# A hybrid decoder step on one core: the tokens of every weight product split 512 and 64 instead of into two equal halves

## The chip, the core and the metric

The kernel runs on one core of a Trainium2 chip. The metric is device time in microseconds from launch to end. TensorE (PE) multiplies matrices: it loads up to 128 columns of a stationary operand (a row of its own in the trace, on "PEld") and then streams the columns of a moving operand past it, with the result in PSUM. VectorE (DVE), ScalarE (ACT) and GpSimd (POOL) work element by element; SyncE (SP) here only issues DMAs.

## What is computed

One decoder layer runs over 592 tokens: 16 meta tokens, 512 prompt tokens and 64 sample tokens (8 sequences of 8). Cut to the products that matter here:

```python
z = x @ w_in                                   # (592, 2048) @ (2048, 5376)
ret_o = retention(...); swa_o = attention(...) # small products, per head
h = LN(ALPHA * x + concat(ret_o, swa_o) @ w_out)              # (576, 2048) @ (2048, 2048)
f = (silu(h @ w_ffn_gate) * (h @ w_ffn_up)) @ w_ffn_down      # 2048 -> 5632 -> 2048
y = LN(ALPHA * h + f)
```

After the keys and values the meta tokens are dropped: `T` is 592 tokens, `TL` 576. All inputs and outputs are float32.

## The kernel before

The activations lie transposed in SBUF, features on the 128 partitions and tokens along the free dimension. A weight comes in pieces of 512 x 128 (four blocks of 128 x 128, `KP = 4`), and each block is the stationary operand. Precision is kept by splitting: every weight block is rounded to `wh` (ACT, line 1014) with the rest in `wl` (DVE, line 1331, or POOL), every activation to `xh` and `xl` (`hh`/`hl`, `mh`/`ml` and `fh`/`fl` further on), and each product is three: `wh*xh`, `wh*xl` and `wl*xh`. These split tiles have the type float32r; everything else on TensorE (transposes, retention, attention, column sums, all into the PSUM tile `A`) has plain float32.

The weight products write the PSUM tile `G`, shaped 128 x 2 x 2 x 512: two buffers `par`, each of two banks of 512 float32. One product of a weight block takes two matmuls, `n = 0` and `n = 1`, one for each bank, with the same stationary block: `NT = 296` tokens each when the meta tokens are included, `NL = 288` each without them. The trace has a weight load of its own for each of the two.

The order on each engine is written by hand and kept by semaphores. `piece` does `w_in` (line 551), `out_piece` does `w_out` (line 591), lines 972 and 566 do the gate and up products, `down` does `w_down` (line 577). Between the pieces of `w_in` and `w_out` stand small products of retention and attention, so that these hide behind weight products. `piece_lo` tells PE that a weight piece is split; `piece_used` tells the others that its product is done; `g_free` gives a buffer of `G` back once ACT or DVE has read it, all 576 or 592 tokens in one instruction (through `gt` and `gl`, two runs of 296 or 288).

Of the kernel before, what the change touches and what calls it, by code (L numbers as in the profile page):

```python
# [9 lines left out]
ALU = mybir.AluOpType  # L10
ACT = mybir.ActivationFunctionType
# [16 lines left out]
T = TP + TS  # L28
# [120 lines left out]
def hymba_step_kernel(nc, I, O):  # L149
# [10 lines left out]
    with ExitStack() as ctx:  # L160
# [117 lines left out]
        A = ctx.enter_context(nc.psum_tensor("A", [P, 4, 512], F32))  # L278

        def gt(par):  # L280
            return G[:, par, :, 0:NT]

        def gl(par):
            return G[:, par, :, 0:NL]

        def halves(ap):
            return ap.rearrange("p (h t) -> p h t", h=2)
# [248 lines left out]
        def _(pe):  # L536
            def piece(b, q, par, use, hi, lo, first=False, ks=(0, KP), t0=0):


                nt = NT if t0 == 0 else NL  # L540
                if ks[0] == 0:
                    pe.wait_ge(piece_lo, b * 4 + (q + 5))
                    if q == 0 and not first:
                        pe.wait_ge(g_free[par], use)
                if first:
                    pe.wait_ge(x_lo, KP * q + ks[1])
                for k in range(*ks):
                    kk = KP * q + k
                    for w, x, one in ((wh, hi, kk == 0), (wh, lo, False), (wl, hi, False)):
                        for n in range(2):  # L550
                            mm = pe.matmul(G[:, par, n, 0:nt], w[:, q, k, :], x[:, kk, t0 + n * nt:t0 + (n + 1) * nt],  # L551
                                           start=one, stop=(kk == KT - 1 and w is wl))
                if ks[1] == KP:
                    mm.then_inc(piece_used, 1)

            def ffn_tile(b, par, use):

                for q in range(SLOTS):
                    pe.wait_ge(piece_lo, b * 4 + (q + 5))
                    if q == 0:  # L560
                        pe.wait_ge(g_free[par], use)
                    for k in range(KP):
                        kk = KP * q + k
                        for w, x, one in ((wh, hh, kk == 0), (wh, hl, False), (wl, hh, False)):
                            for n in range(2):
                                mm = pe.matmul(G[:, par, n, 0:NL], w[:, q, k, :], x[:, kk, n * NL:(n + 1) * NL],  # L566
                                               start=one, stop=(kk == KT - 1 and w is wl))
                    mm.then_inc(piece_used, 1)

            def down(b, gs, use, qs_=range(SLOTS)):  # L570
                for q in qs_:
                    pe.wait_ge(piece_lo, b * 4 + (q + 5))
                    pe.wait_ge(g_free[q % 2], use + q // 2)
                    for k in range(KP):
                        for w, x, one in ((wh, fh, k == 0), (wh, fl, False), (wl, fh, False)):
                            for n in range(2):
                                mm = pe.matmul(G[:, q % 2, n, 0:NL], w[:, q, k, :], x[:, gs, k, n * NL:(n + 1) * NL],  # L577
                                               start=one, stop=(k == KP - 1 and w is wl))
                    mm.then_inc(piece_used, 1)

            def out_piece(b, q, use, half, ks=(0, KP)):

                if ks[0] == 0:
                    pe.wait_ge(piece_lo, b * 4 + (q + 5))
                    if q % 2 == 0:
                        pe.wait_ge(g_free[q // 2], use)
                for k in range(*ks):
                    kk = half * (KT // 2) + q % 2 * KP + k
                    for w, x, one in ((wh, mh, q % 2 == 0 and k == 0), (wh, ml, False), (wl, mh, False)):
                        for n in range(2):  # L590
                            mm = pe.matmul(G[:, q // 2, n, 0:NL], w[:, q, k, :], x[:, kk, M0 + n * NL:M0 + (n + 1) * NL],  # L591
                                           start=one, stop=(q % 2 == 1 and k == KP - 1 and w is wl))
                if ks[1] == KP:
                    mm.then_inc(piece_used, 1)
# [365 lines left out]
            for p in range(2 * SLOTS):  # L960
                pe.wait_ge(piece_lo, B_FFN * 4 + (p + 5))
                if p < 2:
                    pe.wait_ge(g_free[p], U_FFN)
                if p:
                    pe.wait_ge(h_lo, KP * (p // 2) + KP)
                for k in range(KP):
                    kk = KP * (p // 2) + k
                    if p == 0:
                        pe.wait_ge(h_lo, k + 1)
                    for w, x, one in ((wh, hh, kk == 0), (wh, hl, False), (wl, hh, False)):  # L970
                        for n in range(2):
                            mm = pe.matmul(G[:, p % 2, n, 0:NL], w[:, p % SLOTS, k, :], x[:, kk, n * NL:(n + 1) * NL],
                                           start=one, stop=(kk == KT - 1 and w is wl))
                mm.then_inc(piece_used, 1)
            gate_up(B_FFN, U_FFN, 1)
# [30 lines left out]
        def _(act):  # L1006
# [34 lines left out]

            def copy_tile(b, par, dst, t0=0):
                act.wait_ge(piece_used, b * 4 + 4)
                return act.copy(halves(dst[:, t0:T]), gt(par) if t0 == 0 else gl(par))

            def tokens_first(h, i):
                t0, n = CHUNKS[i]
# [41 lines left out]
            def prompt(h):  # L1089
                act.wait_ge(head_in, h * 16 + 16)  # L1090
                for t in range(8):
                    b = h * RET_BLOCKS + 6 + t // 4
                    hi(b + 1, t % 4)
                    if t % 4 == 3:
                        act.wait_ge(piece_used, b * 4 + 4)
                        act.activation(halves(gate[:, t // 4, M0:T]), gl(t // 4), ACT.Silu).then_inc(g_free[t // 4], 1)
                    if 2 <= t:
                        tokens_first(h, t - 2)
                    if 4 <= t:
                        root(h, t - 3)  # L1100
# [170 lines left out]
            def gate_up(b0, gs, u0, m0=0):  # L1271
                with act.Fori(m0, KP) as m:
                    b = m * 2 + b0
                    his(b + 1, range(3))
                    act.wait_ge(piece_used, b * 4 + 4)
                    act.activation(halves(sg[:, :]), gl(0), ACT.Silu).then_inc(g_free[0], 1)
                    hi(b + 1, 3)
                    his(b + 2, range(3))
                    act.wait_ge(g_free[1], m + (u0 + 1))
                    act.copy(fh[:, gs, bass.ds(m, 1), :], fu[:, :].rearrange("p (o t) -> p o t", o=1)).then_inc(f_hi, 1)  # L1280
                    hi(b + 2, 3)
# [3 lines left out]
                    his(r + (b0 + 1), range(4))  # L1285

            act.wait_ge(piece_used, B_FFN * 4 + 7)
            act.activation(halves(sg[:, :]), gl(0), ACT.Silu).then_inc(g_free[0], 1)
            act.wait_ge(g_free[1], U_FFN + 1)
            act.copy(fh[:, 0, 0, :], fu[:, :]).then_inc(f_hi, 1)  # L1290
            hi(B_FFN + 2, 3)
# [33 lines left out]
        def _(dve):  # L1325
# [215 lines left out]
            def residual(p):  # L1541

                if p % 2:
                    r = p // 2
                    dve.wait_ge(piece_used, B_OUT * 4 + (p + 1))
                    c.link(dve.tensor_tensor(yb[:, r, :], f32(xh[:, r, M0:T]), f32(xl[:, r, M0:T]), ALU.add))
                    dve.scalar_tensor_tensor(out=halves(yb[:, r, :]), in0=halves(yb[:, r, :]), scalar=ALPHA, in1=gl(r % 2),
                                             op0=ALU.mult, op1=ALU.add).then_inc(g_free[r % 2], 1)

            def ret_lo(p):  # L1550
# [77 lines left out]
            def complete(b, q, r):  # L1628

                dve.wait_ge(shifted, r + 1)  # L1630
                dve.wait_ge(piece_used, b * 4 + (q + 1))
                y = yb[:, bass.ds(r, 1), :].rearrange("p o (h t) -> p (o h) t", h=2)
                dve.tensor_tensor(y, y, gl(q // 2), ALU.add).then_inc(g_free[q // 2], 1)

            b = B_OUT + KT // 2
# [45 lines left out]
            def gate_up(b0, gs, u0, m0, first=0):  # L1681
                with dve.Fori(first, KP) as m:
# [2 lines left out]
                    los(b + 2, range(3))  # L1685
                    dve.wait_ge(g_free[0], m + (u0 + 1))
                    dve.wait_ge(piece_used, b * 4 + 8)
                    dve.tensor_tensor(halves(fu[:, :]), gl(1), halves(sg[:, :]), ALU.mult).then_inc(g_free[1], 1)
                    lo(b + 2, 3)
                    dve.wait_ge(f_hi, m + m0 + 1)  # L1690
                    dve.tensor_tensor(fl[:, gs, bass.ds(m, 1), :], fu[:, :].rearrange("p (o t) -> p o t", o=1),
# [1 line left out]

            def add(b, q, r):
                dve.wait_ge(piece_used, b * 4 + (q + 1))
                y = yb[:, r, :].rearrange("p o (h t) -> p (o h) t", h=2)
                return dve.tensor_tensor(y, y, gl(q % 2), ALU.add)  # L1697

            def downs(b0):
# [5 lines left out]

            dve.wait_ge(g_free[0], U_FFN + 1)
            dve.wait_ge(piece_used, B_FFN * 4 + 8)
            dve.tensor_tensor(halves(fu[:, :]), gl(1), halves(sg[:, :]), ALU.mult).then_inc(g_free[1], 1)
            lo(B_FFN + 2, 3)
            dve.wait_ge(f_hi, 1)  # L1710
            dve.tensor_tensor(fl[:, 0, 0, :], fu[:, :], f32(fh[:, 0, 0, :]), ALU.subtract).then_inc(f_lo, 1)
# [253 lines left out]
```

## Time and profile before

| what | value |
|---|---|
| time, median of 2 runs | 2858.84 us (2856.83 and 2860.84) |
| span of the profiled execution (first to last instruction) | 2812.3 us |
| left outside the span, against the median | 46.5 us |
| PE busy | 2695.9 us, 96% of the span, 19929 matmuls |
| DVE / ACT / POOL busy | 1127.6 / 745.6 / 362.5 us |
| mean granted TensorE clock | 0.978 |

The whole time of the profiled execution is not listed beside its span; the median of the two runs stands in for it, and what the span leaves of it counts as fixed. A busy PE is not one at its peak: the ends of matmuls are modelled and overlap, so durations of single matmuls are no prices. The spacing of their starts is: in the chain that ended last, a row "x384" gives the time that 384 matmuls took one after the other. A granted clock of 1.00 is 2.4 GHz, 0.50 is 1.2 GHz.

### The profile page before, as it was taken

To read this page: it belongs to the slowest core of one execution; us is meant where nothing else is said; L and a number is where in the kernel's file an instruction comes from. 1 tells how busy PE (TensorE), PEld (TensorE's weight loads), DVE (VectorE), ACT (ScalarE), POOL (GpSimd) and SP (SyncE) were. 2 spreads that over 40 slices of the span, in tenths; PEclk is the share of its full clock that TensorE was granted. 3 is DMA by queue.
4 is the path that set the end of the run, shared out by engine and by line. 5 is a ranking of instruction groups with operands and counts; after the bars stand their busy time and mean duration, and the time that the engine had idled before them with its cause. 6 is when DMAs were issued, how large, how long until landed. Compare 5 with 4: busy or idle time off the path is not lost.

```text
span 2812.3 us, 52158 instructions
## 1 busy us (share of the span) xinstructions
PE 2695.9 (96%) x19929; PEld 2618.7 (93%) x19929; DVE 1127.6 (40%) x1885; ACT 745.6 (27%) x1384; POOL 362.5 (13%) x318
## 2 busy tenths in 40 slices
PE   6999999999999996999999999999999999999993
PEld 5999999998778896999999999999999999999993
DVE  6334343434665457323333232323232323333346
ACT  4222222223443224322222222222222222222223
POOL 4102020202442178100000000000000000000002
PEclk9999999999999997999999999999999999999997
DMA  5324132322222221222222222222222222222231
GB/s 158 88 62 122 58 119 60 121 70 84 57 55 75 66 82 38 86 83 86 86 83 86 82 86 82 85 83 85 82 86 84 84 84 84 86 82 84 84 112 68
DMA packets 411228, 235.25 MB, mean 84 GB/s; under 512 B 14848, under 2 KB 404432, under 8 KB 409696
## 3 DMA queue, kind: packets, MB, share of 16 engines
q1 hardware_dynamic: 401936, 204.00, 25.1%
q0 software_dynamic: 8512, 25.08, 2.8%
q10 hardware_dynamic: 688, 4.85, 0.5%
q8 instruction: 69, 1.13, 0.2%
q14 instruction: 23, 0.19, 0.0%
HBM read 218.99 MB, written 15.34 MB: 83 GB/s over the span
## 4 chain that ended last, share of the span: by engine, by line
PE 90%; DVE 5%; ACT 2%; POOL 1%; issue 1%; DMA 1%; ACTq 0%; DVEq 0%; POOLq 0%
PE G L566 38%; PE G L577 20%; PE G L551 18%; PE G L591 7%; PE A L684 2%; PE A L704 1%; ACT lg L1142 1%; DVE ln_t L1669 1%; PE A L655 1%; DVE yo L1749 1%; DVE hl L1665 1%; DMA xin<-in_meta_tokens 1%; PE A L651 1%; POOL xl L1764 0%; PE A L756 0%
## 5 line engine op out<-in xcount | busy, mean ns | idle before, releaser
L1331 DVE TENSOR_TENSOR wl<-raw,wh 128x512 fp32r<-128x512 f32 x728 | 531.8, 732 | 1180.8 <-ACT wh L1014 1180.5
L1014 ACT CAST wh<-raw 128x512 fp32r<-128x512 f32 x760 | 470.5, 619 | 1472.8 <-PE G L566 571.5
L566 PE MATMUL G<-hh,wh 128*128 128x288 f32 x2752 | 579.2, 292 | 0.0
L566 PE MATMUL G<-hl,wh 128*128 128x288 f32 x2752 | 579.2, 292 | 0.0
L566 PE MATMUL G<-hh,wl 128*128 128x288 f32 x2752 | 579.2, 292 | 0.0
L566 PEld LDWEIGHTS G<-hh,wh 128*128 128x128 f32 x2752 | 437.4, 187 | 0.0
L566 PEld LDWEIGHTS G<-hl,wh 128*128 128x128 f32 x2752 | 437.4, 187 | 0.0
L566 PEld LDWEIGHTS G<-hh,wl 128*128 128x128 f32 x2752 | 437.4, 187 | 0.0
L551 PE MATMUL G<-xh,wh 128*128 128x288 f32 (+1 forms) x1344 | 308.3, 311 | 5.6 <-issue 4.1
L577 PE MATMUL G<-fh,wh 128*128 128x288 f32 x1408 | 297.1, 292 | 0.0
L577 PE MATMUL G<-fh,wl 128*128 128x288 f32 x1408 | 296.6, 292 | 0.0
L577 PE MATMUL G<-fl,wh 128*128 128x288 f32 x1408 | 296.5, 292 | 0.0
L551 PE MATMUL G<-xl,wh 128*128 128x288 f32 (+1 forms) x1344 | 293.5, 300 | 0.0
L551 PE MATMUL G<-xh,wl 128*128 128x288 f32 (+1 forms) x1344 | 292.0, 299 | 0.0
L1697 DVE TENSOR_TENSOR yb<-yb,G 128x576 f32 (+1 forms) x176 | 132.7, 754 | 291.3 <-PE G L577 291.3
L551 PEld LDWEIGHTS G<-xh,wh 128*128 128x128 f32 x1344 | 218.5, 192 | 28.7 <-issue 25.3
L577 PEld LDWEIGHTS G<-fh,wl 128*128 128x128 f32 x1408 | 223.8, 187 | 0.0
L577 PEld LDWEIGHTS G<-fl,wh 128*128 128x128 f32 x1408 | 223.8, 187 | 0.0
L577 PEld LDWEIGHTS G<-fh,wh 128*128 128x128 f32 x1408 | 223.7, 187 | 0.0
L551 PEld LDWEIGHTS G<-xl,wh 128*128 128x128 f32 x1344 | 220.4, 191 | 0.0
L551 PEld LDWEIGHTS G<-xh,wl 128*128 128x128 f32 x1344 | 220.0, 191 | 0.0
L1935 POOL DMA_DIRECT2D g_row<-in_ln_ffn_g x1 | 0.6, 608 | 1574.1 <-PE G L577 1574.1
(251 smaller groups left out, 2371.2 us busy)
## 6 DMA issues: line engine op xcount, KB each, us to landing
raw<-in_w_ffn_gate SPq DMA_DIRECT2D x176, 256.0 KB, 2.9
raw<-in_w_ffn_up SPq DMA_DIRECT2D x176, 256.0 KB, 2.9
raw<-in_w_ffn_down SPq DMA_DIRECT2D x176, 256.0 KB, 2.7
raw<-in_w_in SPq DMA_DIRECT2D x168, 256.0 KB, 2.9
raw<-in_w_out SPq DMA_DIRECT2D x64, 256.0 KB, 2.7
states<-in_state_ret POOLq DMA_DIRECT2D x32, 256.0 KB, 4.7
out_ret_s<-states POOLq DMA_DIRECT2D x32, 256.0 KB, 2.6
xin<-in_x_prompt ACTq DMA_DIRECT2D x4, 1024.0 KB, 8.5
```

What stands on the lines that cost most here:

```text
L551: mm = pe.matmul(G[:, par, n, 0:nt], w[:, q, k, :], x[:, kk, t0 + n * nt:t0 + (n + 1) * nt], start=one, stop=(kk == KT - 1 and w is wl))
L566: mm = pe.matmul(G[:, par, n, 0:NL], w[:, q, k, :], x[:, kk, n * NL:(n + 1) * NL], start=one, stop=(kk == KT - 1 and w is wl))
L577: mm = pe.matmul(G[:, q % 2, n, 0:NL], w[:, q, k, :], x[:, gs, k, n * NL:(n + 1) * NL], start=one, stop=(k == KP - 1 and w is wl))
L591: mm = pe.matmul(G[:, q // 2, n, 0:NL], w[:, q, k, :], x[:, kk, M0 + n * NL:M0 + (n + 1) * NL], start=one, stop=(q % 2 == 1 and k == KP - ...
L651: pe.matmul(A[0:n, 2, 0:DK], q_rot[:, k, t0:t0 + n], state[:, k, :], start=(k == 0), stop=False)
L655: mm = pe.matmul(A[:, 3, k * DK:(k + 1) * DK], kd[0:n, c % 2, k * P:(k + 1) * P], vt[0:n, c % 2, :], start=True, stop=True)
L684: mm = pe.matmul(A[:, 2, c0:c0 + DEC_T], states[:, b, k, e * P:(e + 1) * P], q_rot[:, k, TP + b * DEC_T:TP + (b + 1) * DEC_T], start=False ...
L704: mm = pe.matmul(A[:, bank, k * DK:(k + 1) * DK], kb[0:TS, b % 2, k * P:(k + 1) * P], vt_s[0:TS, :], start=True, stop=True)
L1014: act.copy(wh[:, q], raw[:, q]).then_inc(piece_hi, 1)
L1142: act.activation(lg[:, n % 2, i, c0:], lg[:, n % 2, i, c0:], ACT.Exp, bias=small[:, s0 + i:s0 + i + 1], accum_out=small[:, s0 + 4 + i:s0 + ...
L1331: dve.tensor_tensor(wl[:, q], raw[:, q], f32(wh[:, q]), ALU.subtract).then_inc(piece_lo, 1)
L1697: return dve.tensor_tensor(y, y, gl(q % 2), ALU.add)
```

## The change

The two matmuls of a weight product no longer take half of the tokens each. The first takes 512 and fills its bank, the second takes what is left: 64 tokens, or 80 with the meta tokens. The banks, the buffers, the number and order of matmuls and all semaphores stay. As the 576 or 592 results now lie in one run of PSUM, the instructions that read them see one run instead of two. Cut to one of each kind (the same loop stands at five places, the same reading at nine):

```diff
         def gt(par):
-            return G[:, par, :, 0:NT]
+            return G[:, par, :, :].rearrange("p h t -> p (h t)")[:, 0:T]
 
         def gl(par):
-            return G[:, par, :, 0:NL]
+            return G[:, par, :, :].rearrange("p h t -> p (h t)")[:, 0:TL]
+
+        def spans(n):
+
+            return ((0, 0, 512), (1, 512, n))
...
             def piece(b, q, par, use, hi, lo, first=False, ks=(0, KP), t0=0):
-                nt = NT if t0 == 0 else NL
...
-                        for n in range(2):
-                            mm = pe.matmul(G[:, par, n, 0:nt], w[:, q, k, :], x[:, kk, t0 + n * nt:t0 + (n + 1) * nt],
+                        for n, c0, c1 in spans(T - t0):
+                            mm = pe.matmul(G[:, par, n, 0:c1 - c0], w[:, q, k, :], x[:, kk, t0 + c0:t0 + c1],
                                            start=one, stop=(kk == KT - 1 and w is wl))
...
                         for w, x, one in ((wh, hh, kk == 0), (wh, hl, False), (wl, hh, False)):
-                            for n in range(2):
-                                mm = pe.matmul(G[:, par, n, 0:NL], w[:, q, k, :], x[:, kk, n * NL:(n + 1) * NL],
+                            for n, c0, c1 in spans(TL):
+                                mm = pe.matmul(G[:, par, n, 0:c1 - c0], w[:, q, k, :], x[:, kk, c0:c1],
                                                start=one, stop=(kk == KT - 1 and w is wl))
...
             def copy_tile(b, par, dst, t0=0):
                 act.wait_ge(piece_used, b * 4 + 4)
-                return act.copy(halves(dst[:, t0:T]), gt(par) if t0 == 0 else gl(par))
+                return act.copy(dst[:, t0:T], gt(par) if t0 == 0 else gl(par))
...
             def add(b, q, r):
                 dve.wait_ge(piece_used, b * 4 + (q + 1))
-                y = yb[:, r, :].rearrange("p o (h t) -> p (o h) t", h=2)
+                y = yb[:, r, :].rearrange("p o t -> p (o t)")
                 return dve.tensor_tensor(y, y, gl(q % 2), ALU.add)
```

On PE the shapes change and nothing else. Where the meta tokens are dropped in the first head (line 551 before, 554 after; `xh`, `xl` are the split activations, `wh`, `wl` the split weights, and "x2" the two matmuls of a product) there stood:

```order
L551 MATMUL G<-xh,wh 128x296 x2
L551 MATMUL G<-xl,wh 128x296 x2
L551 MATMUL G<-xh,wl 128x296 x2
L551 MATMUL G<-xh,wh 128x288 x2
L551 MATMUL G<-xl,wh 128x288 x2
L551 MATMUL G<-xh,wl 128x288 x2
```

and there now stands, on the same engine at the same place:

```order
L554 MATMUL G<-xh,wh 128x512
L554 MATMUL G<-xh,wh 128x80
L554 MATMUL G<-xl,wh 128x512
L554 MATMUL G<-xl,wh 128x80
L554 MATMUL G<-xh,wl 128x512
L554 MATMUL G<-xh,wl 128x80
L554 MATMUL G<-xh,wh 128x512
L554 MATMUL G<-xh,wh 128x64
L554 MATMUL G<-xl,wh 128x512
L554 MATMUL G<-xl,wh 128x64
L554 MATMUL G<-xh,wl 128x512
L554 MATMUL G<-xh,wl 128x64
```

Nothing moved past anything: a long and a short matmul alternate where two equal ones stood. The rows of DVE and ACT are the same before and after but for their line numbers.

## Rows read from the trace of the kernel before

**Rows 1.** The page: busy time by engine, and shares of the chain by engine.

```profile
PE 2695.9 (96%) x19929; PEld 2618.7 (93%) x19929; DVE 1127.6 (40%) x1885; ACT 745.6 (27%) x1384; POOL 362.5 (13%) x318
...
PE 90%; DVE 5%; ACT 2%; POOL 1%; issue 1%; DMA 1%; ACTq 0%; DVEq 0%; POOLq 0%
```

**Rows 2.** The chain that ended last, in order of time: start us, us, what.

```profile
975.66 98.78 PE G L591 x744
...
1137.26 174.72 PE G L566 x1344
1311.98 49.92 PE G L577 x384
```

**Rows 3.** The chain in two stretches of line 551: 296 columns, then 288.

```profile
59.92 30.14 PE G L551 x221
...
99.93 25.12 PE G L551 x190
```

**Rows 4.** Groups by line, PE, shapes apart: xcount | busy us, mean ns | idle before.

```profile
L566 PE MATMUL G<-hh,wh 128*128 128x288 f32 x2752 | 579.2, 292 | 0.0
...
L577 PE MATMUL G<-fh,wh 128*128 128x288 f32 x1408 | 297.1, 292 | 0.0
...
L551 PE MATMUL G<-xh,wh 128*128 128x288 f32 x768 | 172.8, 306 | 0.0
...
L551 PE MATMUL G<-xh,wh 128*128 128x296 f32 x576 | 135.5, 317 | 5.6 <-issue 4.1 <-POOL xl L1764 1.5
...
L591 PE MATMUL G<-mh,wh 128*128 128x288 f32 x512 | 114.3, 304 | 3.5 <-DVE ml L1620 3.5
...
L684 PE MATMUL A<-q_rot,states 128*128 128x8 f32 x256 | 43.4, 313 | 0.0
...
L972 PE MATMUL G<-hh,wh 128*128 128x288 f32 x64 | 16.8, 350 | 22.4 <-DVE hl L1665 22.4
```

**Rows 5.** Timeline of PE and its weight loads at 1840 us: start, us.

```profile
1840.14 0.42 PE L566 MATMUL G<-hl,wh 128*128 128x288 f32 x2
1840.27 0.32 PEld L566 LDWEIGHTS G<-hh,wl 128*128 128x128 f32 x2
1840.40 0.42 PE L566 MATMUL G<-hh,wl 128*128 128x288 f32 x2
```

**Rows 6.** The chain at line 684 (8 columns), at 171 and at 175 us.

```profile
170.91 3.13 PE A L684 x28
...
174.99 5.55 PE A L684 x26
```

**Rows 7.** The chain at line 655: plain float32, 256 columns.

```profile
155.56 0.86 PE A L655 x4
```

**Rows 8.** Groups by line, weight loads alone (PEld), shapes apart.

```profile
L566 PEld LDWEIGHTS G<-hh,wh 128*128 128x128 f32 x2752 | 437.4, 187 | 0.0
...
L637 PEld LDWEIGHTS A<-q_rot,k_rot 128*128 128x128 f32 x64 | 8.4, 192 | 0.0
...
L628 PEld LDWEIGHTS A<-ident,k_rot 128*128 128x128 f32 x32 | 4.4, 141 | 0.0
...
L637 PEld LDWEIGHTS A<-q_rot,k_rot 128*64 128x64 f32 x16 | 1.2, 136 | 0.8 <-issue 0.8
```

**Rows 9.** Busy time by stretch; behind POOL the granted clock, DMA share and GB/s.

```profile
30.00:56.00 26.00, 22.38 (x146) 21.10 (x147) 23.68 (x47) 12.15 (x19) 21.62 (x16) 1.00 0.18 53
666.00:970.00 304.00, 289.47 (x2133) 249.41 (x2134) 173.06 (x473) 115.29 (x359) 88.88 (x100) 1.00 0.23 63
```

**Rows 10.** Line 684 alone by stretch: us, PE and PEld busy, granted clock.

```profile
171.00:174.40 3.40, 3.40 (x33) 3.40 (x32) 1.00 0.35 99
174.60:180.80 6.20, 6.20 (x30) 6.20 (x30) 0.50 0.00 0
```

**Rows 11.** The page's groups: the weight splits and DVE's reading of `G`.

```profile
L1331 DVE TENSOR_TENSOR wl<-raw,wh 128x512 fp32r<-128x512 f32 x728 | 531.8, 732 | 1180.8 <-ACT wh L1014 1180.5
...
L1697 DVE TENSOR_TENSOR yb<-yb,G 128x576 f32 (+1 forms) x176 | 132.7, 754 | 291.3 <-PE G L577 291.3
```

More of the change, by code:

```diff
@@ L575, in down @@
                         for w, x, one in ((wh, fh, k == 0), (wh, fl, False), (wl, fh, False)):
-                            for n in range(2):
-                                mm = pe.matmul(G[:, q % 2, n, 0:NL], w[:, q, k, :], x[:, gs, k, n * NL:(n + 1) * NL],
+                            for n, c0, c1 in spans(TL):
+                                mm = pe.matmul(G[:, q % 2, n, 0:c1 - c0], w[:, q, k, :], x[:, gs, k, c0:c1],
                                                start=one, stop=(k == KP - 1 and w is wl))
@@ L589, in out_piece @@
                     for w, x, one in ((wh, mh, q % 2 == 0 and k == 0), (wh, ml, False), (wl, mh, False)):
-                        for n in range(2):
-                            mm = pe.matmul(G[:, q // 2, n, 0:NL], w[:, q, k, :], x[:, kk, M0 + n * NL:M0 + (n + 1) * NL],
+                        for n, c0, c1 in spans(TL):
+                            mm = pe.matmul(G[:, q // 2, n, 0:c1 - c0], w[:, q, k, :], x[:, kk, M0 + c0:M0 + c1],
                                            start=one, stop=(q % 2 == 1 and k == KP - 1 and w is wl))
@@ L970, in _ @@
                     for w, x, one in ((wh, hh, kk == 0), (wh, hl, False), (wl, hh, False)):
-                        for n in range(2):
-                            mm = pe.matmul(G[:, p % 2, n, 0:NL], w[:, p % SLOTS, k, :], x[:, kk, n * NL:(n + 1) * NL],
+                        for n, c0, c1 in spans(TL):
+                            mm = pe.matmul(G[:, p % 2, n, 0:c1 - c0], w[:, p % SLOTS, k, :], x[:, kk, c0:c1],
                                            start=one, stop=(kk == KT - 1 and w is wl))
@@ L1095, in prompt @@
                         act.wait_ge(piece_used, b * 4 + 4)
-                        act.activation(halves(gate[:, t // 4, M0:T]), gl(t // 4), ACT.Silu).then_inc(g_free[t // 4], 1)
+                        act.activation(gate[:, t // 4, M0:T], gl(t // 4), ACT.Silu).then_inc(g_free[t // 4], 1)
                     if 2 <= t:
@@ L1275, in gate_up @@
                     act.wait_ge(piece_used, b * 4 + 4)
-                    act.activation(halves(sg[:, :]), gl(0), ACT.Silu).then_inc(g_free[0], 1)
+                    act.activation(sg[:, :], gl(0), ACT.Silu).then_inc(g_free[0], 1)
                     hi(b + 1, 3)
@@ L1287, in _ @@
             act.wait_ge(piece_used, B_FFN * 4 + 7)
-            act.activation(halves(sg[:, :]), gl(0), ACT.Silu).then_inc(g_free[0], 1)
+            act.activation(sg[:, :], gl(0), ACT.Silu).then_inc(g_free[0], 1)
             act.wait_ge(g_free[1], U_FFN + 1)
@@ L1546, in residual @@
                     c.link(dve.tensor_tensor(yb[:, r, :], f32(xh[:, r, M0:T]), f32(xl[:, r, M0:T]), ALU.add))
-                    dve.scalar_tensor_tensor(out=halves(yb[:, r, :]), in0=halves(yb[:, r, :]), scalar=ALPHA, in1=gl(r % 2),
+                    dve.scalar_tensor_tensor(out=yb[:, r, :], in0=yb[:, r, :], scalar=ALPHA, in1=gl(r % 2),
                                              op0=ALU.mult, op1=ALU.add).then_inc(g_free[r % 2], 1)
@@ L1631, in complete @@
                 dve.wait_ge(piece_used, b * 4 + (q + 1))
-                y = yb[:, bass.ds(r, 1), :].rearrange("p o (h t) -> p (o h) t", h=2)
+                y = yb[:, bass.ds(r, 1), :].rearrange("p o t -> p (o t)")
                 dve.tensor_tensor(y, y, gl(q // 2), ALU.add).then_inc(g_free[q // 2], 1)
@@ L1687, in gate_up @@
                     dve.wait_ge(piece_used, b * 4 + 8)
-                    dve.tensor_tensor(halves(fu[:, :]), gl(1), halves(sg[:, :]), ALU.mult).then_inc(g_free[1], 1)
+                    dve.tensor_tensor(fu[:, :], gl(1), sg[:, :], ALU.mult).then_inc(g_free[1], 1)
                     lo(b + 2, 3)
@@ L1707, in _ @@
             dve.wait_ge(piece_used, B_FFN * 4 + 8)
-            dve.tensor_tensor(halves(fu[:, :]), gl(1), halves(sg[:, :]), ALU.mult).then_inc(g_free[1], 1)
+            dve.tensor_tensor(fu[:, :], gl(1), sg[:, :], ALU.mult).then_inc(g_free[1], 1)
             lo(B_FFN + 2, 3)
```

## The prediction

> **What bounds the kernel now.** I read the page first: PE is busy for 96% of the span and makes up 90% of the chain that ended last, while DVE, ACT and POOL are busy for 40%, 27% and 13% [rows 1]. A busy PE need not be a full one, so the next view is the chain in order of time. There 1344 matmuls of line 566 follow each other in 174.72 us and 384 of line 577 in 49.92 us [rows 2]: 130.0 ns from start to start in both. In a stretch of 296 columns line 551 takes 30.14/221 = 136.4 ns, in one of 288 columns 25.12/190 = 132.2 ns [rows 3], and line 591 takes 98.78/744 = 132.8 ns [rows 2]. At the granted clock of 1.00, 288 columns at one per cycle are 120 ns. So the weight products run at nearly a column per cycle, one after the other, for most of the kernel, and what counts is the time from the start of one pair of matmuls to the start of the next.
>
> How many pairs there are follows from the groups by shape. Each has three groups of equal size (hi x hi, hi x lo, lo x hi); for each, one row stands in [rows 4]. Line 566: 3 x 2752/2 = 4128 pairs; 577: 2112; 551: 1152 pairs of 288 and 864 of 296; 591: 768; 972: 96. Together 9120.
>
> What keeps a pair from going faster is in the timeline with weight loads. The two loads for a new stationary block start at 1840.27, the first matmul on that block at 1840.40, and the matmuls before it had started at 1840.14 and (130 ns on) at 1840.27 [rows 5]. So a load starts with the matmul just ahead of its own, never earlier, and it has the time of that one matmul to finish in. Today each load is covered by 288 columns. After the change one load in two (that of the short matmul) is covered by 512 columns, and the other (that of the next long one) by 64 or 80.
>
> **What a load costs.** Line 684 shows it bare: plain float32, 128 weight columns, only 8 moving columns [rows 4]. 28 such matmuls take 3.13 us, 111.8 ns each; later, at half the clock, 26 take 5.55 us, 213.5 ns each [rows 6, 10]. 8 columns cannot fill that, and 213.5 ns is 256 cycles at 1.2 GHz: two cycles for each of 128 weight columns, 107 ns at 2.4 GHz and some 5 more. Does the float32r load of the weight products cost the same? Its record lasts 187 ns; that of a plain load of 128 columns 192, of 64 columns 136, and of a transpose, also 128 columns, 141 [rows 8]. 64 columns less make 56 ns, about two cycles a column. The float32r load is like the plain one and not like the transpose's, so I take 112 ns. The bounds: 62 ns if it were like a transpose's (112 less the 50 between the records), and 130 ns if it is the load that sets today's 130 ns, which the rows don't exclude.
>
> **The change, part by part.**
>
> The long matmul. Scaled from 288 columns it takes 512 x 130.0/288 = 231 ns. Lower bound: plain float32 takes 0.86/4 = 215 ns for 256 columns [rows 7], which is 512 cycles and 2 ns; if float32r had only such a small extra, 512 columns would take 215 too. I take 231, because 296 columns cost more than 288 in line 551 by 4.2 ns for 8, nearer to 0.45 ns a column than to a fixed extra.
>
> The short matmul. Its own 64 columns are 29 ns by the same scale (80: 36), less than the 112 of the load that must run beside it, so its slot is 112 ns in both cases. A pair then takes 231 + 112 = 343 ns where two halves took 260: **83 ns more**. The number of columns is unchanged; what is added is the load that has lost its cover.
>
> The sum, pair by pair: line 566, 4128 x 83 = 342 us; 577, 2112 x 83 = 175 us; 551 with 288, whose long matmul scales to 235 ns, 1152 x (235 + 112 - 264.4) = 95 us; with 296, 864 x (236 + 112 - 272.8) = 65 us; 591, 768 x (236 + 112 - 265.6) = 63 us; 972 waits 22.4 us for DVE's `hl` [rows 4], which covers about half of its 96 pairs: 4 us. That is 744 us.
>
> What of it falls into waits that PE has anyway: between 666 and 970 us, where the chain goes to and fro between PE and the softmax on ACT and DVE, PE is idle for 304.0 - 289.5 = 14.5 us, and at the start (30 to 56 us, waiting for POOL's `xl`) for 3.6 us [rows 9]. A slower PE comes to such waits later; I take off 10 and 3 us. Some 35 pairs run at half the clock behind line 684, where the same reckoning adds 512/1.2 + 213 - 480 = 160 ns instead of 83: 3 us more. Net 734 us.
>
> Everything else is worth nothing. ACT and DVE read the same 576 or 592 elements from `G` in one run instead of two; line 1697 takes 754 ns, and DVE sits idle for 291.3 us ahead of its 176 instances, waiting for PE [rows 11]. Were each 100 ns slower, that idle time would still hide it. The weight splits have 1180.8 us of idle time ahead of them [rows 11], so the pipeline of DMA, ACT and DVE only gains room. The cover in both cases is a PE that is last; it stays last.
>
> The span becomes 2812.3 + 734 = 3546 us. The 46.5 us that the span leaves of the median 2858.84 are launch and end and don't change: **3593 us**, 26% slower.
>
> **The rivals.**
>
> *Two loads fit behind the long matmul* (the other side). If, while 512 columns stream, the load of the short matmul and the one after it could both be made, 215 to 231 ns would cover 2 x 107, and nothing would be exposed. The 10 ns that each matmul takes beyond its 120 would, if they belong to the load, vanish as well: 512 and 64 columns at 2.4 GHz with 2 ns each are 244 ns, 16 less than now: 9120 x 16 = 146 us less, 2713 us; if they belong to the columns, a pair stays at 260 ns and the time at 2859. It is decided by whether a load may start before the matmul two ahead of its own has ended. Against it: rows 5, where no load does, though the program is known far ahead. 4 in 100. The Trainium skill ("TensorE: Matmul & The Clock Gate", section "Back-to-back issue gap") lists 518 cycles for 512 columns and about 60 for up to 64; by this a pair would take an estimated 241 ns, and the time would be 2859 - 9120 x 0.019 = 2686 us. It calls that table the gap of an isolated matmul without weight loads; line 684's 112 ns for 8 columns disagrees with it wherever each matmul loads.
>
> *The load is a single pass*, as for transposes: slot 62 ns, pair 293, 33 more: some 9000 x 33 less 20 for the 296 pairs, 280 us, 3125 us in all. For it: 187 ns is a recorded length, not a spacing. Against: it matches the plain loads within 5 ns. 5 in 100.
>
> *A narrow float32r product goes as plain float32 does*, in two records, each with its load. Line 684 has 256 records [rows 4] for 4 heads x 32 matmuls of the program, so a plain matmul is two. Then the slot is 224 ns, a pair 455: 195 more, 9000 x 195 = 1755 us, some 4600 us. No float32r matmul under 288 columns is in the trace, so nothing speaks against it but that the 288 ones have one record each. 6 in 100.
>
> *The clock falls.* PE would wait for loads in a part of each pair in which it streams now, and the granted clock might go to 1.2 GHz: a pair then takes 427 + 213 = 640 ns, 380 more, about 6300 us. For it: at line 684 the clock went from 1.00 to 0.50 while PE did little but load [rows 10]. Against: there 8 columns stood to each load; between 666 and 970 us, with waits and small products among the weight products, it stayed at 1.00 [rows 9]. 3 in 100.
>
> **How the numbers follow.** My forecast, the exposed double load, has 82 in 100. Inside it the pair lies between 215 + 112 = 327 ns (67 more: 67/83 x 734 = 592 us, 3451 us) and 231 + 130 = 361 ns (101 more: 893 us, 3752 us). The rivals lie far outside and hold 18 in 100 together, so the range stays with the forecast, a little widened for waits that are absorbed or added differently: 3400 to 3770 us. A difference of 2% is about what a measurement of this kernel can tell from none. Slower holds the forecast and the last three rivals, 96 in 100; of the first rival's 4, 2 go to faster and 2 to no change.
>
> **What would show it.** In the profile after, PE's spacing in the chain at lines 569 and 580 should be 171 ns a matmul on average (343 a pair), in the timeline unequal: about 231 ns behind a long start and 112 behind a short one, with the load of the next long matmul beginning at the short one's start. The records should still number 19929, the granted clock stay near 0.98, DVE and ACT keep their busy times with longer idle times ahead. A pair of 244 to 260 ns would show that loads go further ahead than rows 5 let see; one of 290 a single-pass load; a doubled count of short records the plain treatment; a clock of 0.5 the last rival. The prediction is wrong outright if float32r's load is not what line 684 shows, the one row of another type on which the sum rests.

## The result, and the profile after

The changed kernel takes 3530.87 us (3529.73 and 3532.01) where the kernel before took 2858.84 (2856.83 and 2860.84), 1.235 times as long. The ratio on record is 1.2429, with a 95% interval of 1.2294 to 1.2563; it answers to some 2841 us for the kernel before, less than either of these two. The forecast was 3593 us, in a range of 3400 to 3770. The profiled execution, itself 3529.73 us, has a span of 3528.2 us, so only 1.5 us lie outside it. The kernel before has executions of two lengths, near 2815 to 2822 us and near 2854 to 2863 us: the one whose profile stands ahead was a short one, and the ratios with intervals lean on short ones where any ran.

The page of the changed kernel, busy time by engine and the chain's shares; its counterpart is [rows 1]:

```profile
PE 3420.6 (97%) x19929; PEld 2954.5 (84%) x19929; DVE 1118.5 (32%) x1885; ACT 748.6 (21%) x1384; POOL 359.6 (10%) x318
PE 96%; DVE 2%; ACT 1%; POOL 0%; DMA 0%; issue 0%; ACTq 0%; DVEq 0%; POOLq 0%
```

The number of matmuls and loads is the same, DVE and ACT work about as long as before, and PE still ends last, more alone than before. PE's loads are busy for 84% of the span instead of 93%: there are now more times in which nothing is loaded.

The chain that ended last, in order of time (start us, us, what); lines 569 and 580 answer to 566 and 577 of [rows 2]:

```profile
1341.25 229.97 PE G L569 x1344
1571.22 65.71 PE G L580 x384
1636.93 131.41 PE G L569 x768
```

A matmul takes 229.97/1344 = 171.1 ns on average, a pair 342.2 ns; 260.0 stood there before, 343 was forecast. For line 554 the chain in a stretch of 512 and 80 columns, and in one of 512 and 64:

```profile
58.74 31.56 PE G L554 x183
...
109.89 15.11 PE G L554 x88
```

These are 345 and 343 ns a pair. 80 columns cost some 2 ns more than 64, where 16 columns at 0.45 ns would be 7, which says that it is not the short matmul's own columns that set its slot.

The timeline of PE and its loads at 1800 us (start, us; "x2" puts the long and the short of a product in one row), as [rows 5] before:

```profile
1800.01 0.51 PE L580 MATMUL G<-fh,wh 128*128 128x512 f32 x2
1800.32 0.30 PEld L580 LDWEIGHTS G<-fl,wh 128*128 128x128 f32 x2
1800.35 0.51 PE L580 MATMUL G<-fl,wh 128*128 128x512 f32 x2
1800.67 0.30 PEld L580 LDWEIGHTS G<-fh,wl 128*128 128x128 f32 x2
1800.70 0.50 PE L580 MATMUL G<-fh,wl 128*128 128x512 f32 x2
1801.01 0.19 PEld L580 LDWEIGHTS G<-fh,wh 128*128 128x128 f32 x1
```

The load for a new block starts at 1800.32, with the short matmul ahead of it. One load's record lasts 0.19 us and the two together 0.30, so the second load starts 0.11 us behind the first; then no further load starts until 1800.67, some 0.24 us later. In the single records of the feed-forward products the loads start 108.3 and 233.9 ns apart by turns (means). So by the load starts a pair is 108 ns with a load that nothing long enough covers, and 234 ns for the long matmul.

Work on `G` by DVE, the group at line 1700 (1697 in [rows 11]):

```profile
L1700 DVE TENSOR_TENSOR yb<-yb,G 128x576 f32 (+1 forms) x176 | 132.7, 754 | 462.8 <-PE G L580 462.8
```

754 ns as before, with more idle time ahead. Reading in one run costs DVE nothing and gains it nothing.

### The profile page after: what moved, and what is told of

Read it like the earlier page. It is cut to its first block, busy times and chain, and to the rows that moved or that the text cites. A ratio compares the mean times of both kernels' runs of the same rounds, so it can differ in the third digit from the quotient of the medians.

```text
span 3528.2 us, 52158 instructions
## 1 busy us (share of the span) xinstructions
PE 3420.6 (97%) x19929; PEld 2954.5 (84%) x19929; DVE 1118.5 (32%) x1885; ACT 748.6 (21%) x1384; POOL 359.6 (10%) x318
## 4 chain that ended last, share of the span: by engine, by line
PE 96%; DVE 2%; ACT 1%; POOL 0%; DMA 0%; issue 0%; ACTq 0%; DVEq 0%; POOLq 0%
PE G L569 40%; PE G L580 20%; PE G L554 20%; PE G L594 8%; PE A L687 1%; PE A L707 1%; PE G L975 1%; PE A L816 1%; PE A L658 1%; DVE yo L1752 0%; PE A L805 0%; PE A L792 0%; PE A L654 0%; DMA xin<-in_meta_tokens 0%; DVE ln_t L1672 0%; DVE hl L1668 0%
## 5 line engine op out<-in xcount | busy, mean ns | idle before, releaser
L569 PE MATMUL G<-hl,wh 128*128 128x512 f32 x2752 | 700.9, 335 | 0.0
L569 PE MATMUL G<-hh,wh 128*128 128x512 f32 x2752 | 696.3, 334 | 0.0
L569 PE MATMUL G<-hh,wl 128*128 128x512 f32 x2752 | 689.4, 332 | 0.0
L569 PEld LDWEIGHTS G<-hh,wl 128*128 128x128 f32 x2752 | 410.5, 188 | 63.8
L580 PE MATMUL G<-fl,wh 128*128 128x512 f32 (+1 forms) x1408 | 358.3, 335 | 0.0
L580 PE MATMUL G<-fh,wh 128*128 128x512 f32 (+1 forms) x1408 | 356.2, 334 | 0.0
L554 PE MATMUL G<-xh,wh 128*128 128x512 f32 x1344 | 350.4, 342 | 5.1 <-issue 4.2
L580 PE MATMUL G<-fh,wl 128*128 128x512 f32 (+1 forms) x1408 | 353.0, 332 | 0.0
L554 PE MATMUL G<-xl,wh 128*128 128x512 f32 x1344 | 346.1, 339 | 0.0
L554 PE MATMUL G<-xh,wl 128*128 128x512 f32 x1344 | 345.5, 338 | 0.0
```

The source lines that it names most:

```text
L554: mm = pe.matmul(G[:, par, n, 0:c1 - c0], w[:, q, k, :], x[:, kk, t0 + c0:t0 + c1], start=one, stop=(kk == KT - 1 and w is wl))
L569: mm = pe.matmul(G[:, par, n, 0:c1 - c0], w[:, q, k, :], x[:, kk, c0:c1], start=one, stop=(kk == KT - 1 and w is wl))
L580: mm = pe.matmul(G[:, q % 2, n, 0:c1 - c0], w[:, q, k, :], x[:, gs, k, c0:c1], start=one, stop=(k == KP - 1 and w is wl))
```

## The experiments

The theory, called the load theory, is this: a load of 128 float32r weight columns takes some 108 ns and starts with the matmul ahead of its own, so the slot of a matmul is the longer of its own columns and the next load; a pair costs the sum of its two slots. The rivals: a short matmul is dear in itself (a floor, or more cycles a column); the reading across the bank boundary costs; a load of a repeated block is cheaper than one of a new block. All but the last start from the changed kernel. Times are of the device, ratios those to the kernel before, and the spacing is that of the chain in the feed-forward products.

**The reading alone.** Equal halves that meet at the bank boundary:

```diff
         def gl(par):
-            return G[:, par, :, :].rearrange("p h t -> p (h t)")[:, 0:TL]
+            s0 = 512 - first(TL)
+            return G[:, par, :, :].rearrange("p h t -> p (h t)")[:, s0:s0 + TL]
+
+        def first(n):
+            return n // 2
 
         def spans(n):
 
-            return ((0, 0, 512), (1, 512, n))
+            return ((0, 512 - first(n), 0, first(n)), (1, 0, first(n), n))
...
-                            for n, c0, c1 in spans(TL):
-                                mm = pe.matmul(G[:, par, n, 0:c1 - c0], w[:, q, k, :], x[:, kk, c0:c1],
+                            for n, o, c0, c1 in spans(TL):
+                                mm = pe.matmul(G[:, par, n, o:o + c1 - c0], w[:, q, k, :], x[:, kk, c0:c1],
```

(The other reading and the other four loops change in the same way.)

> Equal halves again, but laid so that they meet at the bank boundary: 288 (296) tokens at the end of the first bank and 288 (296) at the start of the second, read in one run as in the changed kernel. Only the reading part of the change is left. Load theory (the loss is a weight load that has lost its cover): 260 ns a pair, the time of the kernel before within 1%. Reading theory (part of the loss comes from reading across the bank boundary in one run): slower by more than 2%.

Measured: 2860.58 us; the kernel before, run beside it, had a median of 2858.28. The ratio, 1.0106 with an interval of 0.9982 to 1.023, does not by itself rule out 2%. The first feed-forward stretch of the chain:

```profile
1142.47 179.20 PE G L574 x1344
```

Its pairs take 266.7 ns and not 260, but so do those of the kernel before in its common execution (below). The spacing shows nothing lost by the reading, and a median that differs by 2.3 us leaves it next to nothing of the some 670 us that the change costs: the loss lies in the split.

**320 and 256, 352 and 224, 448 and 128.** The same edit but for one line, here against the one above (and the same with 352 and 448):

```diff
         def first(n):
-            return n // 2
+            return 320
```

> 320 tokens and 256 (272 with meta tokens). Load theory: the short matmul's 256 columns take 256 x 0.451 = 116 ns, longer than a load of 107 to 112, so nothing is exposed: 260 ns a pair, no change. Rival, unequal or narrow matmuls are dear in themselves (say four cycles a column under 288): 145 + 427 = 572 ns a pair, some 5600 us.

Measured: 2855.97 us, 2.3 us under the median of the kernel before beside it; a ratio of 1.0089 (1.0042 to 1.0135). The first feed-forward stretch of the chain:

```profile
1137.13 179.20 PE G L574 x1344
```

266.7 ns a pair, the same as two equal halves of 288. No change, as the load theory has it: 256 columns still cover a load.

> 352 tokens and 224 (240 with meta tokens). Load theory: the long matmul 159 ns, the short one 101 by its columns but 107 to 112 by the next load: 266 to 271 ns, 6 to 11 more than 260, 50 to 90 us, 2 to 3% slower; had the load cost 130 ns, 289 ns a pair and 10% slower; had it been a single pass of 62 ns, no change. Narrow theory (four cycles a column): 159 + 373 = 532 ns, some 5200 us.

Measured: 2909.58 us, a ratio of 1.0285 (1.0144 to 1.0426), by which it is unclear whether it is slower by 2%; it is 51 us over the median of the kernel before. The chain in this kernel, its first feed-forward stretch:

```profile
1156.28 182.19 PE G L574 x1344
```

271.1 ns a pair, the upper end of what the load theory gave, and 4.4 ns more than the 266.7 of the two runs before it. A little under 256 columns the load begins to show: 352 columns at the 133.3/288 ns of those two runs and a load of 108 ns make 271. That bounds its price from both sides: 130 ns would have made 289 ns of it and 62 ns nothing.

> 448 tokens and 128 (144 with meta tokens). Load theory with what the changed kernel showed (0.457 ns a column in the long matmul, 108 ns for the load behind the short one): 205 + 108 = 313 ns a pair, 29 less than with 512 and 64: 3531 - 9120 x 0.029 = 3266 us. If a short matmul's price grew with its own columns beside the load, the pair would lie above 313 by up to 128 x 0.45 = 58 ns; if narrow matmuls went at four cycles a column, 205 + 213 = 418 ns, 4200 us.

Measured: 3277.29 us, a ratio of 1.1464 (1.141 to 1.1518), 11 us over the expectation. The chain's first feed-forward stretch:

```profile
1262.63 210.56 PE G L574 x1344
```

313.3 ns a pair, where 313 was expected. The price of the exposed load stays the same from 224 to 64 columns in the short matmul; only the long one's columns move the pair. The single records of the feed-forward products say it directly: from the start of the long matmul's load to the start of the short one's it is 108.3 ns in all three splits, and from there to the next load 162.8, 205.0 and 233.9 ns for 352, 448 and 512 columns. The matmuls' own records add something: the long one's starts 102, 60 and 29 ns behind that of a short one of 224, 128 and 64 columns, which is what the short one's columns take at 0.46 ns each. So the short matmul itself is not dear; the wait for the load lies inside the record of the long matmul behind it.

**Half a load, once behind the short matmul, once behind the long one.** `c` weight columns instead of 128, except at the ends of an accumulation (cut to one of the five loops):

```diff
+        def wide(n, ends):
+            return P if ends else (64, P)[n]      # the other kernel: (P, 64)[n]
...
-                                mm = pe.matmul(G[:, par, n, 0:c1 - c0], w[:, q, k, :], x[:, kk, c0:c1],
+                                c = wide(n, one or (kk == KT - 1 and w is wl))
+                                mm = pe.matmul(G[0:c, par, n, 0:c1 - c0], w[:, q, k, 0:c], x[:, kk, c0:c1],
```

> The changed kernel (512 and 64 tokens), but the long matmul takes only 64 of the 128 weight columns, in all products but the first and last of an accumulation, so that the first 512 tokens of half the output features are left incomplete. Load theory: the load that is exposed behind the short matmul halves from 108 to 54 ns, a pair takes 288 instead of 342 ns, the span falls from 3528 us by some 8350 x 54 ns = 450 us to 3080. Floor theory (a short matmul takes 112 ns in itself, whatever is loaded): the short one is unchanged, so is the pair, 3528 us.

Measured: 3108.59 us in one execution, with a span of 3107.0. Its timeline of PE and loads at 1800 us:

```profile
1800.10 0.25 PEld L574 LDWEIGHTS G<-hh,wh 128*64 128x64 f32 x2
1800.13 0.46 PE L574 MATMUL G<-hh,wh 128*64 128x512 f32 x2
1800.40 0.25 PEld L574 LDWEIGHTS G<-hl,wh 128*64 128x64 f32 x2
1800.42 0.45 PE L574 MATMUL G<-hl,wh 128*64 128x512 f32 x2
```

Where 0.30 us stood for the two loads, 0.25 stands: the second starts 0.06 us behind the first instead of 0.11. The chain's first feed-forward stretch:

```profile
1200.73 198.43 PE G L574 x1344
```

A pair takes 295 ns, the full loads at the ends of each accumulation among them, and the span is 421 us shorter with the number of columns that stream the same; 288 ns and 450 us were expected. The short matmul was not touched, and the long one's slot has not shrunk: 0.30 us less 0.06 leaves the 0.24 of before. This is the run that rules out the floor.

> The changed kernel, but the short matmul takes only 64 of the 128 weight columns, in all products but the first and last of an accumulation, so that the last 64 (80) tokens of half the output features are left incomplete. Load theory: the load that is halved is the one that lies behind 512 columns and is covered anyway: 342 ns a pair, span 3528 us as with the full load. Floor theory (the short matmul has its price in itself, which falls with its size): less than 342. If loading beside the stream is what stretches 512 columns from 213 to 234 ns, the pair falls to some 332 ns and the span by about 90 us.

Measured: 3548.21 us in one execution, a span of 3546.6. The chain's first feed-forward stretch:

```profile
1344.12 231.74 PE G L574 x1344
```

344.9 ns a pair, 2.7 more than in the changed kernel (why is open). Halving the other load gains nothing, so it was covered. Nor does it give back the difference between 512/2.4 = 213 ns and the 234 that the long matmul takes: that does not shrink with the load beside it. The floor theory, by which the short matmul should have become cheaper, falls here again.

**The short one first.**

```diff
-            return ((0, 0, 512), (1, 512, n))
+            return ((1, 512, n), (0, 0, 512))
```

> The changed kernel with the two matmuls of a product exchanged: 64 (80) tokens first, then 512. Now the load exposed behind the short matmul is a second load of the stationary block that the array already holds, and the new block's load lies behind 512 columns. Load theory: a load costs the same whatever block it brings: 342 ns a pair, 3530 us. If a repeated block came cheaper, the pair would fall towards 260 ns and the time towards 2860 us.

Measured: 3548.33 us, a ratio of 1.2422 (1.2386 to 1.2458). The chain's first feed-forward stretch:

```profile
1360.25 229.97 PE G L569 x1344
```

The same 229.97 us as in the changed kernel, to the last digit. A load of the block that the array already holds costs what a new one does. It is 17 us slower than the changed kernel; the span is 19.5 us longer, and 19.0 of these lie ahead of line 569 (1360.25 against 1341.25). Ahead of it the granted clock is 0.50 for 126 us, against 106 in the changed kernel. If PE works through all of these 20 us, they cost some 10, by an estimate; the rest is open.

**Both short.** Two matmuls of 192 columns (the five loops pass `one`, which marks the first product of an accumulation):

```diff
-        def spans(n):
-            return ((0, 0, 512), (1, 512, n))
+        def spans(n, one):
+            return ((0, 0, 512 if one else 192), (1, n - 192, n))
```

> Two matmuls of 192 columns in each product but the first of an accumulation (tokens 0 to 192 and the last 192), so that a third of the columns is left out and the outputs are incomplete. Load theory: both slots are set by the load, 2 x 108 = 217 ns a pair, whose columns alone would take 2 x 88 = 175; a span of some 2400 to 2500 us. Column theory (time goes by columns at 0.457 ns): 175 ns a pair, some 2100 us. If narrow matmuls are dear in themselves (four cycles a column), 2 x 320 = 640 ns.

Measured: 2523.88 us in one execution, a span of 2522.2. The chain in two feed-forward stretches:

```profile
1045.18 152.01 PE G L569 x1344
1241.99 86.72 PE G L569 x768
```

113 ns a matmul, the first products of 512 columns among them. By columns it would be 88. A third of the arithmetic is left out and the feed-forward pair falls only from 260 or 267 to 226 ns: both slots are set by the load. The spacing is nearer to line 684's 111.8 ns [rows 6] than to the 108 of the changed kernel, so where loads follow each other without a long matmul between them they take some 3 to 4 ns more. 217 ns a pair was 4% too low, and the span of 2522 us lies over the expected 2400 to 2500.

**The kernel before, profiled again.** No edit.

> The kernel before, unchanged, profiled again: the profiled execution had a span of 2812 us, most timed ones take 2858. If the 46 us lie outside the span (launch and end, as the prediction took it), the span is again 2812 us. If they lie in the matmuls, a profile at 2858 us has a span of some 2857 and a spacing of about 133 instead of 130 ns in the feed-forward products: 12480 matmuls x 3.5 ns = 44 us.

Measured: 2858.89 us, with a span of 2857.3. Two feed-forward stretches of its chain, the first of which answers to the last of [rows 2]:

```profile
1320.72 51.20 PE G L577 x384
1371.92 102.40 PE G L566 x768
```

133.3 ns a matmul where 130.0 stood. The 46 us lie inside the span, and nearly all of them in the spacing.

## Why the prediction was right, and where it was off

*What bounds the kernel*: right. PE was last before and is last after; DVE's and ACT's busy times stayed, and their shares of the chain fell from 5% and 2% to 2% and 1%.

*What a load costs, 112 ns, and that it starts with the matmul ahead of its own*: right, shown by half a load behind the short matmul (gain 421 us) and behind the long one (no gain), and by five splits whose pairs follow one rule. In the changed kernel it is 108 ns. The reading that carried it was line 684, a bare load of plain float32, together with the lengths of the load records [rows 6, 8]; a float32r load costs nearly the same. The Trainium skill ("TensorE: Matmul & The Clock Gate", section "LDWEIGHTS (loading the stationary operand)") gives the time of a load in ns as its columns over 1.2, by which 128 columns would be an estimated 107 ns and 64 an estimated 53; the 108 ns and the 0.06 us of these runs agree.

*The pair, 343 ns*: right, 342.2. It was composed of 231 and 112 and turned out as 234 and 108, so two small errors met; scaled from the 133.3 ns of the common execution the long one would have been put at 237.

*The sum*: 734 us were forecast on the span, 715.9 were measured (3528.2 - 2812.3). By stages, from the first matmul of one line to the first of the next (the last to its own last matmul): the feed-forward products 512 us longer (517 forecast), `w_out` 58 (63), the first gate and up products 4 (4), `w_in` with the head's products among it 142 (150 after taking off the waits and adding the half clock). No term was too small, and none too large by more than a tenth.

*The step that failed* is the last one: "The 46.5 us that the span leaves of the median 2858.84 are launch and end and don't change". Of the 62 us between 3593 and 3531, 18 belong to the sum and 44 to this. Launch and end take some 1.5 us: an execution of the kernel before that took 2815.01 us has a span of 2813.4. What looked like launch and end was the difference between two executions of the kernel before: the profiled one had 130.0 ns between matmuls in the feed-forward products, the common one has 133.3, and 12480 matmuls times 3.3 ns are 41 us of the 45 between the two spans. That the range held in spite of it is owed to its width. The changed kernel should have been set against the span alone. Against the common execution before (2857.3 us) the change costs 671 us.

*What would show it*: the forecast of about 231 ns behind a long start and 112 behind a short one is wrong for the matmuls' records. In the timeline a long matmul's record starts 0.03 us behind the start of its own load (1800.32 and 1800.35), long before the 0.19 us of that load's record are over; so the spacing of the records is some 313 and 29 ns. The starts of the loads, at 108 and 234 ns, show what was meant. That the load of the next long matmul begins at the short one's start is right.

*The rivals*: two loads behind one long matmul did not happen; no load starts between 1800.43 and 1800.67. By the gaps for isolated matmuls that the Trainium skill lists ("TensorE: Matmul & The Clock Gate", section "Back-to-back issue gap") the pair would have been an estimated 241 ns and the kernel faster; the trace has 342. A single pass, plain treatment in two records (the count is still 19929) and a fall of the clock (mean 0.980, before 0.978) did not happen either. The 3125 us given for the single pass don't follow from its terms, 2859 + 280 being 3139; nothing else hung on it. None of the splits run here beats the kernel before: with 576 columns at a nearly fixed price each, a pair costs the same for all splits whose shorter part covers a load (288, 256), and more for all others (224, 128, 64).

## What to carry to other kernels

When each matmul brings its own stationary block, count slots and not columns: a slot is the longer of its own columns and the load of the next block, and a long matmul's surplus does not help the short one behind it. Split the moving columns so that every part still covers a load: here that takes an estimated 235 to 240 columns of float32r (108 ns at 0.45 to 0.46 ns a column; 256 covered it, 224 did not). Equal parts are the safe choice, and a bank filled to its end was worth nothing by itself. The price of a bare load could be read before the change, from the place in the same kernel where a load has almost nothing beside it. And what a span leaves of a time is only fixed if both come from the same execution.

## What was not expected of the hardware

Two executions of the same kernel before differ in the feed-forward products: 130.0 against 133.3 ns from matmul to matmul at a granted clock of 1.00, with the same shapes and the same order. What sets the one or the other is open. The profiles of equal halves in one run and of 320 and 256 both have 133.3; none of the 14 executions of these two kernels was under 2853 us, while 4 of the 13 of the kernel before beside them were under 2822. Whether reading in one run has lost these 1.4%, the runs don't show.

At the granted clock of 1.00 a float32r column costs more than a cycle in all these runs: 512 columns take 234 ns by the load starts, 9.7% over 213, and 288 take 130 or 133, 8 to 11% over 120. It grows with the columns and not with the number of matmuls, and halving the load beside the long matmul did not remove it.
